# RG-LRU: two of the four step tiles of every other head pair move to memory kept for the last norm's weights

## The edit

The tiles `r` and `inp` of the head pairs 0, 2 and 4 lie in rows 12 to 15 of `uT`; `a_` and `tau` stay shared by all pairs. The sigmoids wait for the output rows of the pair two before, and the tanh, which is the first to write `a_` or `tau`, waits for those of the pair just before. The copy of the last norm's weights into `gain_dup` goes from the start of VectorE's work on the RG-LRU to its last step, behind the output rows of pair 4.

```diff
         def tmp_of(n):
-            return [tmp[n % 2][:, j, :] for j in range(4)]
+            pair = [tmp[n % 2][:, j, :] for j in range(4)]
+            return pair if n // 2 % 2 else [uT[:, 12 + 2 * (n % 2) + j, :] for j in range(2)] + pair[2:4]
...
                         act.wait_ge(*lam_in.at(1))
+                        if h >= 2:
+                            act.wait_ge(*yb.at(h - 1))
                         act.activation(tau, r, ACT.Tanh, scale=lam[:, h:h + 1]).then_inc(tanh_a.sem, 1)
...
                     act.wait_ge(*gate_mm.at(n + 1))
-                    if h >= 2:
-                        act.wait_ge(*yb.at(h - 1))
+                    if h >= 4:
+                        act.wait_ge(*yb.at(h - 3))
                     act.activation(tmp_of(h)[j], psum[6 + n % 2][:, :], ACT.Sigmoid,
...
             dve.tensor_scalar(minus_lam, lam, -1.0, None, ALU.mult).then_inc(lam_in.sem, 1)
-            dve.tensor_copy(gain_dup, V("norm_f_w_2", 0, DK).unsqueeze(2).to_broadcast([P, DK, P])).then_inc(gain_in.sem, 1)
             for b in range(BT // 2 + 1):
                 chunk_i = B0 + 2 * b
                 if b == BT // 2:
+                    dve.wait_ge(*yb.at(BT - 2))
+                    dve.tensor_copy(gain_dup, V("norm_f_w_2", 0, DK).unsqueeze(2).to_broadcast([P, DK, P])).then_inc(gain_in.sem, 1)
                     dve.wait_ge(*gate_mm.at(2 * BT))
```

## The program it belongs to

```python
def rglru_mixer(h, w_in, conv_w, conv_b, gate_a_w, gate_a_b, gate_x_w, gate_x_b, lam, w_out):
    xb, g = jnp.split(h @ w_in, 2, axis=-1)
    ...   # causal convolution over 4 positions: xb -> xc
    xh = xc.reshape(B, S, B_HEADS, B_HEAD_DIM)
    r = jax.nn.sigmoid(jnp.einsum('bshi,hij->bshj', xh, gate_a_w).reshape(B, S, B_WIDTH) + gate_a_b)
    i = jax.nn.sigmoid(jnp.einsum('bshi,hij->bshj', xh, gate_x_w).reshape(B, S, B_WIDTH) + gate_x_b)
    log_a = -RG_C * r.astype(jnp.float32) * jax.nn.softplus(-lam.astype(jnp.float32))
    a = jnp.exp(log_a)
    mult = jnp.sqrt(-jnp.expm1(2.0 * log_a))
    bterm = mult * (i * xc).astype(jnp.float32)
    _, hseq = lax.associative_scan(_linear_combine, (a, bterm), axis=1)
    y = hseq.astype(h.dtype) * jax.nn.silu(g)
    return y @ w_out
...
return rms_norm(x, norm_f_w)      # behind the mixer and its residual
```

## The kernel as it stood

| | us |
|---|---|
| time, median of 3 runs (lowest, highest) | 2740.53 (2737.07, 2742.45) |
| profiled execution: its time, its span | 2740.76, 2739.0 |
| stretch of the steps, 2561.70 to 2592.30: length | 30.60 |
| PE busy, VectorE busy, ScalarE busy in it | 27.15, 18.62, 18.83 |
| granted TensorE clock in it, and from 2500.90 to 2531.10 | 0.94, 1.00 |
| TensorE's waits from 2350 to 2739 for the sigmoids of L3039: weight loads, matmuls | 26.5, 19.6 |

### Profiler output for the unedited kernel

The page is one execution under the profiler, slowest core; times in us unless marked ns, Lnnn a source line. Parts: engine busy times, 40 slices in busy tenths (PEclk is TensorE's granted clock), DMA queues, the critical chain, the costliest instruction groups (busy, mean ns, idle before and its releaser), DMA issues.

```text
span 2739.0 us, 29219 instructions
## 1 busy us (share of the span) xinstructions
PE 2520.5 (92%) x10970; PEld 1867.0 (68%) x10970; DVE 1833.0 (67%) x2580; ACT 1378.6 (50%) x1896; POOL 94.7 (3%) x52
## 2 busy tenths in 40 slices
PE   5998879988968999999999999999989999997989
PEld 3453334567856777777777777777768978775667
DVE  5347854655557888888888888888884265626563
ACT  3432233432334666666666676666754452325572
POOL 0000000000010000000000000000120000000000
PEclk8988888999979999999999999999999999999999
DMA  7310010155347999999999999999992333222220
GB/s 243 93 62 0 0 62 24 44 169 179 125 149 274 362 354 365 359 360 360 357 366 357 359 364 352 364 360 361 405 364 85 100 108 93 77 93 84 63 76 31
DMA packets 197125, 575.44 MB, mean 210 GB/s; under 512 B 14793, under 2 KB 114249, under 8 KB 161713
## 3 DMA queue, kind: packets, MB, share of 16 engines
q1 hardware_dynamic: 176720, 516.55, 51.5%
q10 hardware_dynamic: 13344, 31.77, 3.1%
q0 software_dynamic: 6912, 25.17, 2.9%
HBM read 552.99 MB, written 20.47 MB: 209 GB/s over the span
## 4 chain that ended last, share of the span: by engine, by line
PE 82%; DVE 9%; ACT 4%; DMA 3%; issue 2%; ACTq 0%; DVEq 0%; POOLq 0%
PE bank L139 19%; PE bank L1879 12%; PE bank L1884 12%; PE bank L1881 12%; PE bank L472 7%; PE bank L1906 4%; PE bank L147 2%; PE bank L2945 2%; PE bank L1398 2%; PE bank L1399 2%; PE bank L1400 2%; PE bank L1892 1%; PE bank L432 1%; PE bank L1159 1%; DVE work L999 1%
## 5 line engine op out<-in xcount | busy, mean ns | idle before, releaser
L1996 DVE TENSOR_TENSOR rounded_ring<-ring,rounded 128x1024 fp32r<-128x1024 f32 x448 | 522.2, 1219 | 28.6 <-ACT rounded L1990 24.3
L1879 PE MATMUL bank<-rounded 128*128 128x512 f32 x1408 | 455.9, 405 | 2.9 <-ACT rounded L1990 2.9
L1990 ACT ACTIVATE rounded<-ring 128x1024 fp32r<-128x1024 f32 x448 | 438.9, 1061 | 2.5 <-DMA ring<-in_w_dn 2.4
L1881 PE MATMUL bank<-rounded 128*128 128x512 f32 x1408 | 435.7, 391 | 0.0
L1879 PEld LDWEIGHTS bank<-rounded 128*128 128x128 f32 x1408 | 260.8, 189 | 78.8 <-issue 19.6
L1881 PEld LDWEIGHTS bank<-rounded 128*128 128x128 f32 x1408 | 265.2, 188 | 57.3
L1996 DVE TENSOR_TENSOR rounded_end<-work,rounded 128x1024 fp32r<-128x1024 f32 x256 | 296.0, 1217 | 1.5 <-ACT rounded L1990 1.5
L1884 PE MATMUL bank<-rounded_ring,rounded 128*128 128x512 f32 x896 | 277.6, 391 | 4.1 <-DVE rounded_ring L1996 4.1
L1990 ACT ACTIVATE rounded<-work 128x1024 fp32r<-128x1024 f32 x256 | 250.2, 1059 | 6.7 <-DMA work<-in_w_dn 6.7
L139 PE MATMUL bank<-h_hi,w_hi 128*128 128x512 f32 x512 | 210.0, 410 | 15.1 <-DVE h_lo L2677 9.8
L2642 DVE TENSOR_TENSOR w_lo<-ring,w_hi 128x1024 fp32r<-128x1024 f32 x100 | 117.9, 1220 | 142.6 <-ACT w_hi L2633 142.6
(11 more groups left out here) (411 smaller groups left out, 4023.8 us busy)
## 6 DMA issues: line engine op xcount, KB each, us to landing
ring<-in_w_gu SPq DMA_DIRECT2D x192, 1024.0 KB, 6.4
work<-in_w_gu SPq DMA_DIRECT2D x64, 1024.0 KB, 5.3
work<-in_w_dn SPq DMA_DIRECT2D x64, 1024.0 KB, 6.8
ring<-in_w_dn SPq DMA_DIRECT2D x64, 1024.0 KB, 6.7
ring<-in_a_w_in SPq DMA_DIRECT2D x24, 1024.0 KB, 5.2
ring<-in_w_in SPq DMA_DIRECT2D x20, 1024.0 KB, 5.4
work<-in_w_ada SPq DMA_DIRECT2D x18, 1024.0 KB, 5.0
expert_rows<-work ACTq DMA_DIRECT2D x31, 512.0 KB, 6.2
```

The source lines that it names most:

```text
L1879: pe.matmul(bank[:, :], lo, w_hi[:, n * 512:(n + 1) * 512], start=first, stop=False)
L1881: pe.matmul(bank[:, :], hi, w_hi[:, n * 512:(n + 1) * 512], start=False, stop=False)
L1990: act.activation(e_w_hi[h % E_HALVES], w, ACT.Copy).then_inc(S["e_hi"], 1)
L1996: dve.tensor_tensor(w_lo, w, e_w_hi[h % E_HALVES].bitcast(F32), ALU.subtract).then_inc(S["e_lo"], 1)
```

## Measured

The edit saved 0.54% of the run time.

The kernel after took 2725.86 us (median of 5 runs, 2719.21 to 2729.66) against 2737.78 us for the kernel before (5 runs, 2737.07 to 2742.45). The ratio that the runs together give is 0.9946, with a 95% interval from 0.9933 to 0.9959: that is 14.8 us less, between 11.2 and 18.3.

A forecast was written before the change was run, and what follows sets the result against it. TensorE was taken to set the end of the RG-LRU steps, held up by sigmoids awaiting the previous pair's output rows. Savings of 14.5 and 1.6 us, 16.1 us in all, led to 2724.5 us, between 2721 and 2730.

The forecast's parts named there:

- The ring: RG-LRU steps: VectorE's recurrence of one pair, TensorE's tiles of the next and the sigmoids wait on each other, four times.
- The size of a free step: RG-LRU step without the wait: gate block of 4.66 us plus 96 matmuls in 21.88 us, 26.54 us.
- the sum: RG-LRU steps: 14.5 us less over four steps, 1.6 us less from last sigmoid to tiles' end, 16.1 us together.
- what follows them: Work behind the last RG-LRU tiles: claimed to keep its length; no size given.
- The wait moved to the tanh: At the tanh of RG-LRU steps: the wait remains but should cost nothing, with 7 us of slack left.
- The strongest rival: Shared `a_` and `tau` make the tanh hold up the pads: steps stay 30.6 us, 2742 us; no separate chance given.
- The moved copy: Copy of the norm's weights on VectorE: falls into its wait for the last gate matmuls; no size given.

## Looking back

### Why the prediction was right

The main cause of the gain is that the sigmoids no longer wait for the output rows of the pair just before. With that one wait put back, and every tile left at its new place, the kernel took 2739.16 us, 1.0003 times the time of before (0.9993 to 1.0012); without it, 2725.86 us. What TensorE's matmuls waited for the sigmoids fell from 19.6 to 9.8 us.

- **The ring.** The prediction said that TensorE, though the busiest engine, was held in a ring: tiles, recurrence on VectorE, output rows, sigmoid, a free bank, gate matmuls, tiles. The trace after bears it out: in the steps VectorE's recurrence has left the chain of work that ended last, and each step is one run of 96 matmuls and a gate block, the stretch between the tiles of two steps.
- **The size of a free step.** The prediction read it from the one gate block before that had no pair ahead of it: 4.66 us, and 21.88 us of matmuls, 26.54 in all. After, the gate block is 4.66 us and the step 26.48. From the first step's tiles to the end of the last products the time fell from 232.17 to 216.05 us, which is the 16.1 us of the sum. So close a fit is partly luck: the steps to the end of the last tiles gave 16.4 us, 0.3 more than the sum, and what follows them, which was to keep its length, took 83.7 us instead of 83.4.
- **What the sum held without naming it.** The old wait cost its length and, in most steps, some clock: TensorE stood idle for 3.41 us in a middle step, the granted clock of that step was 0.94, and the work behind it ran in part at the lower of the two levels, 1.2 GHz instead of 2.4: the two gate matmuls behind the wait took 3.17 us, and 1.98 after. The kernel before shows it in these lines, the step by engine and TensorE's timeline:

```profile
2592.30:2622.80 30.50, 27.15 (x104) 20.22 (x104) 18.62 (x24) 18.75 (x24) 0.00 (x0) 0.94 0.21 70
...
2593.01 3.17 PE L2892 MATMUL bank<-work_rglru 128*128 128x512 f32 x4 [3.41 <-ACT work_rglru L3039]
```

With 14 idle-filling matmuls in each of the four waits of the kernel before, and the waits left in, the clock was 1.00 in the steps between them, the way from the first step's tiles to the last products was 6.1 us shorter, and the kernel took 2734.01 us, 0.9979 times the time of before (0.9967 to 0.9990). So about 6 of the 16.1 us were clock and 10 were standing still. The prediction named no clock; its sum got both right because the free block and the tile rate were read from a stretch at a clock of 1.00, and the steps after ran at 1.00 too. The Trainium skill, in "TensorE: Matmul & The Clock Gate", section "What's actually happening", says that "the default state is throttled, and activity releases the throttle"; the traces agree in direction, 0.94 with the idle time and 1.00 with it filled.
- **The wait moved to the tanh.** The prediction gave it 7 us of slack. In a middle step after, the output rows end at 2587.89 and the tanh starts at 2594.97, 7.08 us later; the profile shows no wait of any of the twelve. The strongest rival was that the ring closes again there, through the shared `a_` and `tau`; it would have left the steps at 30.6 us, and they take 26.48.
- **The moved copy.** The prediction let the copy of the norm's weights fall into VectorE's wait for the last gate matmuls. It takes 0.69 us, and 6.03 us of idle time are left behind it. With the copy moved alone the kernel took 2741.64 us, 1.0001 times the time of before (0.9991 to 1.0012).
- **What blurs the result.** The measured time fell by 14.8 us (11.2 to 18.3) by the ratio, by 11.9 between the medians and by 11.5 between the profiled spans. The end of the first RG-LRU step's tiles, which comes behind the same instructions, but for the copy, in all these kernels, lay between 2498.25 and 2504.86 in five profiled executions, and latest in the one of the kernel after: a single pair of spans can miss a gain of 16 us by 5. Measured from that point to the end of the last products, the three kernels with the old wait and nothing to fill it lie between 232.00 and 232.28 us. That the median of 2725.86 lies 1.4 us from the 2724.5 of the forecast is partly luck too: the five times of the kernel after span 10.5 us, and the forecast subtracted its 16.1 us from 2740.53, where the five runs before have a median of 2737.78.

### What to carry to other kernels

When a buffer is shared by two steps, look at which operation first writes it: one wait placed there holds up all that hangs behind it, here a bank, two matmuls and the next step. A second home for only the tiles that are written early, with the wait moved to the first write of those that stay shared, can open such a ring, here at no cost in time. A pass of the loop that lacks the wait shows what a free step takes, if its clock is also that of the free loop. Here the first pass did; the last gate block did not: though its sigmoids waited for no output rows, ScalarE had splits and a table load to do ahead of them, TensorE stood idle for 4.93 us, before and after, and the two gate matmuls behind that took 3.39 and 3.68 us instead of 1.98.

### What the runs showed of the hardware

The same wait of TensorE did not always cost clock: with the wait put back, it idled 3.40 us before the third gate matmul in one step and 3.42 us in the next; the first of the two kept a clock of 1.00 and took 28.90 us, the second had 0.94 and took 30.60. In the other two kernels that had this wait and nothing to fill it, all eight waits were followed by slower gate matmuls (2.63 to 3.44 us against 1.98). So one step cannot tell what an idle stretch of this size costs; why that one was spared stays open.

The gate block that is left still holds one change of ScalarE's function, from silu to sigmoid, with a table load of 1.28 us: silu ends at 2584.92 and the sigmoid starts at 2586.23, 1.31 us later. The Trainium skill, in "ScalarE: Activation LUTs", section "What ACT_TABLE_LOAD costs", gives about 1283 ns for the load itself, and the profile's median here is 1283 ns. With the old wait this load started only when the output rows were done, so that its 1.28 us followed each of the four waits of the kernel before:

```profile
2590.98 1.28 ACT L3039 ACT_TABLE_LOAD   x1 [2.46 <-DVE uT L3111]
2592.27 1.26 ACT L3039 ACTIVATE work_rglru<-bank,vec 128x512 f32<-128x512 f32 x2
```

VectorE filled 128x1024 elements by its copy, each weight repeated 128 times, in 0.69 us, about as long as one of its products of half that size takes (128x512, a pair in 1.29 us).
